# Modulation on TensorE and tap sums on VectorE in the opening of the filter stage

## The chip, the cores and the metric

The kernel runs on one core of a Trainium2 chip. The metric is the device time of one execution in microseconds (us), lower is better. A core has TensorE (PE; its weight loads are listed as PEld), VectorE (DVE), ScalarE (ACT), GpSimd (POOL) and SyncE (SP), whose queue issues nearly all DMA transfers here.

## The reference, cut to what matters

The model is two layers of a hybrid backbone. The change concerns what is computed before the loop over the layers: the spectra of the long-convolution filters, and the modulation (shift and scale) of the first layer.

```python
def hyena_filter_spectrum(L, p):
    ...                                            # z: (L, 33) position features
    h = jnp.sin(fq[0] * (z @ w1 + b1))             # 64 hidden units per layer
    h = jnp.sin(fq[1] * (h @ w2 + b2))
    h = (h @ w3).reshape(L, 2, HY_ORDER, D_HY)     # two directions, order 2, 512 channels
    h = h * jnp.exp(-t * deltas)[:, None, None, :]
    h_f, h_b = h[:, 0], h[:, 1]
    ...                                            # joined to 2L taps, divided by their absolute sum
    return jnp.fft.rfft(h_full, axis=0)

mod = jax.nn.silu(cond) @ p['w_ada'] + p['b_ada']  # (1024) @ (1024, 3072), for two streams
shift, scale, gate = jnp.split(mod[:, None, :], 3, axis=-1)
```

L is 1024 for the latents and 128 for the context; both lengths lie side by side in one axis of NT = 1152.

## The kernel before, in words

`filters` is the first large phase. It ends in a barrier of all engines, and the loop over the two layers, which takes most of the time, starts behind it. Every engine runs a list of its own, written out by hand, and waits on semaphores.

**The opening** comes first. TensorE applies w1 for both layers at once (`pre`, line 469), VectorE turns the result into angles within plus and minus pi (`reduce_and_sin`, lines 226 to 231: one operation from PSUM, two that round, three that subtract multiples of 2 pi, one that clamps), and ScalarE takes the sine (line 777). The same is done for w2 (line 475), whose rows for the two layers stand in one 128 x 128 block, so both layers pass the second angle reduction together. The hidden values are split into a high and a low float (`hid`), and six DMAs (lines 415 and 419) copy the halves so that each layer's values fill 128 partitions.

Beside this VectorE computes the first layer's modulation (`modulation`, line 589): 16 slices of 512 KB of `w_ada_first`, for each slice two multiply-and-reduce operations against the two streams' `condb`. ScalarE squares the eight slices of x as they land (line 770), GpSimd adds them up (line 757), and TensorE sums the result over the partitions (line 551); these sums normalise the first layer's input.

Then come the taps of the first **unit** (n = 0). There are four units, layer by order, and four blocks of 128 channels (ct) in each. For a block TensorE multiplies the hidden values by w3, once for each direction d (`hidden_to_taps`, line 491); VectorE multiplies by the decay (`decayed`, line 616); GpSimd forms the sum and the difference of the directions (`both_of`, lines 740 to 750); ScalarE adds up absolute values (`absolute`, line 798); VectorE folds the result (`folds`, lines 641 to 648); TensorE transposes it (`turn`, line 511), and ScalarE and VectorE read the transpose out as a high and a low part (`high_part`, line 808; `low_part`, lines 656 and 661). In the opening all four blocks go through the multiplication first, then all four through folds and transposes.

**The four passes** follow. Pass n runs 17 steps s; at each TensorE multiplies one matrix of the transform by the turned taps (`spectrum`, line 544; in steps 0, 2 and 8 with one more row first, line 541), and between the steps the taps of unit n + 1 are made in the same way: products in steps 2 to 9, folds and transposes in steps 9 to 14. In pass 0 the matrices come from the input and are split on the chip (lines 821 and 678, and stored to `split`); later passes load the split ones two steps ahead (line 354). SP also loads decays (line 343) and stores the spectra (lines 385 to 389). One DMA of 4608 KB copies x into `x_state[0]` (line 431); SP issues it at the end of the opening.

Of the kernel before, what the change touches and what calls it, by code (L numbers as in the profile page):

```python
# [8 lines left out]
ALU = mybir.AluOpType  # L9
ACT = mybir.ActivationFunctionType  # L10
# [213 lines left out]
def reduce_and_sin(dve, chain, pre, ang, cyc, bias, freq):  # L224

    chain(dve.tensor_scalar(ang.rearrange("p (c n) -> p c n", c=3), pre, bias, freq, ALU.add, ALU.mult))
    chain(dve.tensor_scalar(cyc, ang, 1.0 / (2 * math.pi), ROUNDER, ALU.mult, ALU.add))
    chain(dve.tensor_scalar(cyc, cyc, ROUNDER, None, ALU.subtract))
    for part in (TWO_PI_A, TWO_PI_B, TWO_PI_C):
        chain(dve.scalar_tensor_tensor(out=ang, in0=cyc, scalar=-part, in1=ang, op0=ALU.mult, op1=ALU.add))  # L230
    return dve.tensor_scalar(ang, ang, PI_IN, -PI_IN, ALU.min, ALU.max)


def filters(nc, A, ps, modn, cond_kept, ident, ones, sums, x_state, H_dram, Hp_dram, hinv, split):
# [10 lines left out]
    with phase(nc, "fspec") as ph:  # L245
        fpar = ph.sb("fpar", [P, 4])
        hid = [(ph.sb(f"h2h{l}", [P, NT], F32R), ph.sb(f"h2l{l}", [P, NT], F32R)) for l in range(DEPTH)]
# [8 lines left out]
        fold = ph.sb("fold", [P, 4, FOLD])  # L256
        xh = ph.sb("xh", [P, 4, NK, BR], F32R)
        xl = ph.sb("xl", [P, 4, NK, BR], F32R)
        xp = ph.sb("xp", [P, 2, BR])
        w1, w2 = (xp[0:rows, i, 0:DEPTH * HY_FFN].rearrange("p (d n) -> p d n", d=DEPTH) for i, rows in enumerate((HY_EMB, P)))  # L260
# [12 lines left out]
                 "din0", "din1", "ain0", "ain1", "ain2", "ada", "scond", "cst", "hpm", "hpo", "hpst", "w2z", "x", "cond",  # L273
                 "xsq", "xadd", "ssm", "quarter", "kept0", "kept1", "kept2", "spl0", "spl1", "spl2")
        S = {n: ph.sem(n) for n in names}
        s_dec, s_st, s_din = (S["dec0"], S["dec1"]), (S["st0"], S["st1"]), (S["din0"], S["din1"])
        s_ain = (S["ain0"], S["ain1"], S["ain2"])
        s_kept, s_spl = (S["kept0"], S["kept1"], S["kept2"]), (S["spl0"], S["spl1"], S["spl2"])
        s_xin = [ph.sem(f"xin{k}") for k in range(KD)]

        pre = ps[:, 2:5, 0:CH]
        spare = fold[:].rearrange("p a n -> p (a n)")[:, 0:NT]
        xs = (both[:, 2, 1], taps[:, 0, 0], taps[:, 0, 1], taps[:, 1, 0], taps[:, 1, 1], spare, taps[:, 0, 0], taps[:, 0, 1])
        condb = both[:, 3, :, 0:D_MODEL]
# [35 lines left out]
        with nc.Block() as block:  # L320
            @block.sync
            def _(sp):
# [6 lines left out]
                sp.wait_ge(S["w2z"], 1)  # L329
# [2765 lines left out]
```

## Time and profile before

| | us |
|---|---|
| median of 3 runs | 3572.03 (3568.73 to 3573.75) |
| the profiled execution's own time | 3573.18 |
| its span, first to last instruction | 3571.2 |
| TensorE busy in the span | 3278.7 (92%) |
| VectorE busy in the span | 1844.2 (52%) |

The profiled execution is 1.15 us above the median of the runs, and 1.98 us of it lie outside its span. Times in the views count from the span's start. The list of the costliest groups over the whole program is filled by the layer loop, so the opening is read from views of its own stretch: busy times by stretch, the groups of a stretch, and the timeline of single engines. A row of the timeline gives the start, the length, the engine, the line, the operation with its output and input tiles, the shape and the count; in brackets stands the idle time before it and what ended that. Rows of equal instructions that follow each other are merged, and a float32 matmul stands as two records (two passes over its columns).

### The profile page before, as it was taken

What the parts mean: (1) busy time and instruction counts of PE and PEld (TensorE: products, weight loads), DVE (VectorE), ACT (ScalarE), POOL (GpSimd) and SP (SyncE); (2) the same over time, 40 slices, a digit from 0 to 9 for tenths busy, and PEclk for the clock granted to TensorE, in tenths of its full rate; (3) what the DMA queues carried; (4) which work ended last, traced back from release to release, by engine and by line L of the source; (5) the groups of instructions that cost most, each with busy time, mean ns of one, the idle gap of its engine ahead of it and who ended that gap; (6) DMA issues with size and microseconds to landing.
All of it is one profiled execution on the core that took longest, in us unless ns stands there. A gap on an engine that the chain in (4) does not pass through costs nothing. (4 is left out here: it accounts for less than half of the span.)

```text
span 3571.2 us, 47830 instructions
## 1 busy us (share of the span) xinstructions
PE 3278.7 (92%) x18210; PEld 3030.5 (85%) x18210; DVE 1844.2 (52%) x2365; ACT 1084.1 (30%) x1722; POOL 804.7 (23%) x405
## 2 busy tenths in 40 slices
PE   2588889999999999988999799999999999988999
PEld 1366689899999999976899797999999999867999
DVE  7766342445444674268552332544545762387451
ACT  2244352444444112122221332444442112122211
POOL 3223021121222111122122221122122111112223
PEclk6689999999999999999999899999999999999999
DMA  6466543434434443376544523442443434466534
GB/s 208 153 196 212 188 161 126 115 98 126 129 97 119 157 166 125 124 240 214 180 160 148 181 90 116 130 132 89 125 129 123 162 137 141 162 204 209 188 132 165
DMA packets 226221, 540.86 MB, mean 151 GB/s; under 512 B 40180, under 2 KB 98293, under 8 KB 224662
## 3 DMA queue, kind: packets, MB, share of 16 engines
q1 hardware_dynamic: 219126, 513.19, 43.4%
q10 hardware_dynamic: 6912, 25.17, 2.8%
q8 instruction: 122, 2.00, 0.2%
q14 instruction: 61, 0.50, 0.0%
HBM read 403.05 MB, written 162.28 MB: 158 GB/s over the span
## 5 line engine op out<-in xcount | busy, mean ns | idle before, releaser
L2162 PE MATMUL ps<-hh,w_high 128*128 128x384 f32 x1152 | 412.6, 358 | 15.5 <-ACT attn_fout L2347 8.3
L2162 PE MATMUL ps<-hh,w_low 128*128 128x384 f32 x1152 | 389.2, 338 | 0.0
L2162 PE MATMUL ps<-hl,w_high 128*128 128x384 f32 x1152 | 388.4, 337 | 0.0
L1379 PE MATMUL ps<-hh,w_high 128*128 128x384 f32 x1344 | 310.4, 338 | 5.5 <-PEq L116 5.5
L1379 PE MATMUL ps<-hl,w_high 128*128 128x384 f32 x1344 | 306.3, 335 | 0.0
L1379 PE MATMUL ps<-hh,w_low 128*128 128x384 f32 x1344 | 306.0, 335 | 0.0
L2527 DVE TENSOR_REDUCE attn_nmax<-ps 128x1 f32<-128x1280 f32 x144 | 194.3, 1354 | 183.5 <-PE ps L2206 183.5
L2162 PEld LDWEIGHTS ps<-hh,w_high 128*128 128x128 f32 x1152 | 217.7, 189 | 39.3 <-ACT attn_fout L2347 16.1
L1379 PEld LDWEIGHTS ps<-hh,w_high 128*128 128x128 f32 x1344 | 240.0, 188 | 9.9 <-POOLq L1478 6.1
L1379 PEld LDWEIGHTS ps<-hl,w_high 128*128 128x128 f32 x1344 | 240.8, 189 | 0.0
L1379 PEld LDWEIGHTS ps<-hh,w_low 128*128 128x128 f32 x1344 | 240.5, 188 | 0.0
L2454 POOL TENSOR_TENSOR w_low<-w_raw,w_high 128x1024 fp32r<-128x1024 f32 x48 | 117.4, 2446 | 534.6 <-ACT w_high L2340 534.6
L2162 PEld LDWEIGHTS ps<-hl,w_high 128*128 128x128 f32 x1152 | 218.3, 189 | 0.0
L2162 PEld LDWEIGHTS ps<-hh,w_low 128*128 128x128 f32 x1152 | 217.6, 189 | 0.0
L2375 ACT ACTIVATE low<-ps,attn_nmax 128x1280 f32<-128x1280 f32 x144 | 176.8, 1228 | 60.8 <-DVE attn_nmax L2527 60.8
L2547 DVE TENSOR_TENSOR attn_wl<-ps,attn_wh 128x512 fp32r<-128x512 f32 (+2 forms) x200 | 117.1, 586 | 111.8 <-ACT attn_wh L2385 111.7
L1556 DVE TENSOR_TENSOR mixin_zg<-mixin_zg,mixin_yin 128x1152 f32<-128x1152 f32 x24 | 55.6, 2317 | 227.3 <-ACT mixin_zg L1445 227.3
L1839 POOL TENSOR_TENSOR conv_prod<-conv_prod 128x512 f32<-128x512 f32 x64 | 100.8, 1594 | 304.9 <-DVE conv_prod L1848 304.9
L2385 ACT CAST attn_wh<-ps 128x512 fp32r<-128x512 f32 (+2 forms) x200 | 101.2, 506 | 183.0 <-PE ps L2218 183.0
L2347 ACT ACTIVATE attn_fout<-ps 128x384 f32<-128x384 f32 x144 | 70.7, 491 | 270.6 <-PE ps L2162 269.9
L2686 PE MATMUL ps<-hh,branch_wh 128*128 128x384 f32 x576 | 132.7, 338 | 14.1 <-ACT branch_wh L2703 13.9
L2686 PE MATMUL ps<-hl,branch_wh 128*128 128x384 f32 x576 | 132.1, 337 | 0.0
(301 smaller groups left out, 7287.4 us busy)
## 6 DMA issues: line engine op xcount, KB each, us to landing
tables<-in_dft_conv SPq DMA_DIRECT2D x64, 512.0 KB, 4.0
gates<-attn_fout SPq DMA_DIRECT2D x144, 192.0 KB, 1.9
branch_gate<-gates SPq DMA_DIRECT2D x48, 576.0 KB, 4.1
w_raw<-in_w_mg ACTq DMA_DIRECT2D x48, 512.0 KB, 4.0
mixin_grow<-in_w_ada SPq DMA_DIRECT2D x48, 512.0 KB, 3.7
conv_dh<-tables SPq DMA_DIRECT2D x96, 256.0 KB, 2.8
conv_dl<-tables SPq DMA_DIRECT2D x96, 256.0 KB, 3.3
aux<-qk SPq DMA_DIRECT2D x80, 288.0 KB, 6.2
```

Source lines behind the costliest of these rows:

```text
L1379: last = pe.matmul(dst, w[:, b, k, :], x[:, k, cols], start=(k == 0 and n == 0), stop=(k == KD - 1 and n == 2))
L1556: dve.tensor_tensor(zg[:, i % 2], zg[:, i % 2], yin[:, i % 2], ALU.mult).then_inc(S["gated"], 1)
L1839: pool.tensor_tensor(prod[:, p % 2, 2 * b], prod[:, p % 2, 2 * b], prod[:, p % 2, 2 * b + 1], (ALU.subtract, ALU.add)[b]).then_inc(S["gp"], 1)
L2162: last = pe.matmul(ps[:, X_BANK, 0:CH], w[:, j % 2, k, :], x[:, k, (c % 3) * CH:(c % 3 + 1) * CH], start=(k == 0 and n == 0), stop=(k == K ...
L2347: nc.scalar.activation(fout[:, c % 2], ps[:, X_BANK, 0:CH], ACT.Tanh, scale=0.5).then_inc(S["fev"], 1)
L2375: nc.scalar.activation(dst[:, 0:n], flat[:, 1536 * c:1536 * c + n], ACT.Exp, bias=nmax[:, c:c + 1], accum_out=total[:, u % 2, c:c + 1]).th ...
L2385: nc.scalar.copy(weights(wh, u, at, cnt), ps[:, T_BANK, 0:cnt * P].rearrange("p (k c) -> p k c", c=P)).then_inc(S["wh"], 1)
L2454: pool.tensor_tensor(fwl[:, b], fraw[:], fwh[:, b].bitcast(F32), ALU.subtract).then_inc(S["flo"], 1)
L2527: dve.tensor_reduce(nmax[:, c:c + 1], flat[:, 1536 * c:1536 * c + n], AX_X, ALU.max, negate=True).then_inc(S["max"], 1)
L2547: dve.tensor_tensor(weights(wl, u, at, cnt), ps[:, T_BANK, 0:cnt * P].rearrange("p (k c) -> p k c", c=P), weights(wh, u, at, cnt).bitcast( ...
L2686: last = pe.matmul(dst, w[:, b, k, :], x[:, q, cols], start=(k == 0 and n == 0), stop=(k == CT - 1 and n == 2))
```

## The change

The opening is written anew; the passes keep their order.

- The second layer of the filter network runs per network layer, on 64 rows each (`second`). The w2 block is stored twice side by side, so that the result fills 128 partitions and the six copying DMAs go. Only layer 0's angles are reduced and put through the sine in the opening. Layer 1's raw angles are kept in `net`, and their reduction, sine and split stand in pass 0, steps 11 to 15, on VectorE and ScalarE.
- The modulation leaves VectorE. `w_ada` is loaded by rows, eight pieces of 1 MB, and TensorE multiplies each piece by the two columns of the activated condition (`modulation`, 4 matmuls of 512 columns with a weight of 128 x 2 per piece, 32 in all, accumulated in PSUM banks 0, 1, 6 and 7). ScalarE copies the two result rows out, TensorE transposes them in 16 pieces (`modulation_turn`), and ScalarE writes `modn`.
- In the opening VectorE forms the sums and differences of the directions itself (`sums_of`); GpSimd does it for units 1 to 3 as before. VectorE's blocks are now interleaved: folds of a block stand between the decays of later ones.
- SP loads x first, before w3 and `w_ada`; the first matmul waits for five DMAs instead of seven. The copy of x to `x_state[0]` becomes eight pieces, issued in pass 1, steps 4 to 11.

The order of TensorE's opening, before: both network layers, the sums of squares, then the products for the taps (the first of eight pairs and the first transposes are shown).

```order
L469 MATMUL ps<-fspec_both,fspec_xp 128x384 x3
L475 MATMUL ps<-fspec_both,fspec_xp 128x384 x3
L551 MATMUL ps<-ones,fspec_both 128x1 x9
L491 MATMUL ps<-fspec_h2h,fspec_w3s 128x384 x3
L491 MATMUL ps<-fspec_h2l,fspec_w3s 128x384 x3
...
L511 MATMUL ps<-ident,fspec_fold 128x128 x8
```

And now (`fspec_ada` is the loaded piece of w_ada, `fspec_condc` the two columns of the condition):

```order
L469 MATMUL ps<-fspec_both,fspec_xp 128x384 x3
L481 MATMUL ps<-fspec_both,fspec_xp 128x384 x3
L490 MATMUL ps<-fspec_ada,fspec_condc 2x512 x4
L481 MATMUL ps<-fspec_both,fspec_xp 128x384 x3
L490 MATMUL ps<-fspec_ada,fspec_condc 2x512 x16
L513 MATMUL ps<-fspec_h2h,fspec_w3s 128x384 x3
L513 MATMUL ps<-fspec_h2l,fspec_w3s 128x384 x3
L490 MATMUL ps<-fspec_ada,fspec_condc 2x512 x4
```

Five pieces of the modulation stand ahead of the first product for the taps, and one piece ahead of each of the next three; the sums of squares moved behind the fourth product.

VectorE around the second layer's angles in the opening, before (ISA is the multiply-and-reduce of the modulation):

```order
L226 TENSOR_SCALAR fspec_both<-ps,fspec_fpar 128x1152
L227 TENSOR_SCALAR fspec_both<-fspec_both 128x1152
L228 TENSOR_SCALAR fspec_both<-fspec_both 128x1152
L230 SCALAR_TENSOR_TENSOR fspec_both<-fspec_both 128x1152 x3
L231 TENSOR_SCALAR fspec_both<-fspec_both 128x1152
L599 TENSOR_TENSOR fspec_w3s<-fspec_w,fspec_w3s 64x1024
L604 TENSOR_TENSOR fspec_h2l<-fspec_both,fspec_h2h 128x1152
L589 ISA fspec_hout,modn<-fspec_araw,fspec_both 128x1024
```

And now, up to the first block's sum and difference (lines 734 and 735):

```order
L226 TENSOR_SCALAR fspec_both<-ps,fspec_fboth 128x1152
L231 TENSOR_SCALAR fspec_both<-fspec_both 128x1152
L232 TENSOR_SCALAR fspec_both<-fspec_both 128x1152
L238 SCALAR_TENSOR_TENSOR fspec_both<-fspec_both 128x1152 x3
L243 TENSOR_SCALAR fspec_both<-fspec_both 128x1152
L226 TENSOR_SCALAR fspec_net<-ps,fspec_fboth 128x1152
L639 TENSOR_TENSOR fspec_w3s<-fspec_w,fspec_w3s 64x1024
L644 TENSOR_TENSOR fspec_h2l<-fspec_both,fspec_h2h 128x1152
L656 TENSOR_TENSOR fspec_taps<-ps,fspec_decay 128x1152 x2
L731 MEMSET fspec_taps 128x2
L734 TENSOR_TENSOR fspec_both<-fspec_taps 128x1152
L735 TENSOR_TENSOR fspec_both<-fspec_taps 128x1152
```

No modulation stands on VectorE any more; layer 1's raw angles and GpSimd's former two operations do.

VectorE in pass 0 from step 12 on, before (`fspec_dl` is the low half of a transform matrix, `fspec_fold` a folded block):

```order
L678 TENSOR_TENSOR fspec_dl<-fspec_draw,fspec_dh 128x512
L656 TENSOR_TENSOR fspec_xl<-ps,fspec_xh 128x4x128 x2
L645 TENSOR_TENSOR fspec_araw<-fspec_both 128x511
L646 COPY fspec_araw<-fspec_araw 128x1
L648 TENSOR_TENSOR fspec_fold<-fspec_araw 128x256 x2
L678 TENSOR_TENSOR fspec_dl<-fspec_draw,fspec_dh 128x512
L661 COPY fspec_mid<-ps 1x128
L656 TENSOR_TENSOR fspec_xl<-ps,fspec_xh 128x4x128
```

And now:

```order
L720 TENSOR_TENSOR fspec_dl<-fspec_draw,fspec_dh 128x512
L698 TENSOR_TENSOR fspec_xl<-ps,fspec_xh 128x4x128 x2
L238 SCALAR_TENSOR_TENSOR fspec_net<-fspec_net 128x1152 x2
L685 TENSOR_TENSOR fspec_araw<-fspec_both 128x511
L686 COPY fspec_araw<-fspec_araw 128x1
L688 TENSOR_TENSOR fspec_fold<-fspec_araw 128x256 x2
L720 TENSOR_TENSOR fspec_dl<-fspec_draw,fspec_dh 128x512
L703 COPY fspec_mid<-ps 1x128
L698 TENSOR_TENSOR fspec_xl<-ps,fspec_xh 128x4x128
L238 SCALAR_TENSOR_TENSOR fspec_net<-fspec_net 128x1152
L243 TENSOR_SCALAR fspec_net<-fspec_net 128x1152
```

Four operations on layer 1's angles stand between the steps here, two more a step earlier.

The core of the diff, eight columns of indentation taken off:

```diff
-            sp.dma_start(w2[rows, l], A["w2"][l]).then_inc(S["net"], 16)
+            for d in range(2):
+                sp.dma_start(w2[rows, d], A["w2"][l]).then_inc(S["net2"], 16)
+            sp.dma_start(fboth[:, l], A["par"][l][:, a:b]).then_inc(S["net2"], 16)
+        sp.dma_start(condc[:], A["cond_cols"]).then_inc(S["ccol"], 16)
...
+        for k in range(KD):
+            load_x(k)
+        load_w3(0)
+        for k in range(5):
+            load_ada(k)
+        load_decay(0)
+        for k in range(5, KD):
+            load_ada(k)
+        load_decay(1)
...
-        sp.wait_ge(S["hi"], 1)
-        sp.wait_ge(S["lo"], 1)
-        for p in range(2):
-            for half in range(2):
-                sp.dma_start(hid[0][p][half * HY_FFN:(half + 1) * HY_FFN].bitcast(F32),
-                             hid[1][p][0:HY_FFN].bitcast(F32)).then_inc(S["dup"], 16)
-        sp.wait_ge(S["dup"], 64)
-        for p in range(2):
-            sp.dma_start(hid[1][p][0:HY_FFN].bitcast(F32), hid[1][p][HY_FFN:P].bitcast(F32)
-                         ).then_inc(S["dup"], 16)
...
-        sp.dma_start(x_state[0], A["x"]).then_inc(S["x"], 16)
...
+                if n == 1 and 4 <= s < 4 + KD:
+                    sp.dma_start(x_state[0, :, s - 4], A["x"][:, s - 4]).then_inc(S["x"], 16)
...
-        pe.wait_ge(S["net"], 112)
+        pe.wait_ge(S["net"], 80)
...
+        def second(l):
+            rows = slice(l * HY_FFN, (l + 1) * HY_FFN)
+            if l:
+                pe.wait_ge(S["raw"], 1)
+            else:
+                pe.wait_ge(S["net2"], 96)
+                pe.wait_ge(S["sin"], 1)
+            for c in range(3):
+                last = pe.matmul(pre[:, c, :], xp[rows, 1, 0:2 * HY_FFN], h1[rows, c * CH:(c + 1) * CH],
+                                 start=True, stop=True)
+            last.then_inc(S["pre"], 1)
+        def modulation(k):
+            if k == 0:
+                pe.wait_ge(S["scol"], 1)
+            pe.wait_ge(s_ain[k], 16)
+            for c, bank in enumerate(mod_banks):
+                last = pe.matmul(ps[0:2, bank, :], condc[:, k, :], ada[:, k, c], start=(k == 0), stop=(k == KD - 1))
+            last.then_inc(S["ada"], 1)
+        def modulation_turn():
+            pe.wait_ge(S["mrow"], 2)
+            for i in range(NA):
+                last = pe.transpose(ps[:, 0, 2 * i:2 * i + 2], mod_rows[i // 8][:, (i // 4) % 2, (i % 4) * P:(i % 4 + 1) * P],
+                                    ident[0:2, 0:2])
+            last.then_inc(S["mturn"], 1)
...
+        second(0)
+        modulation(0)
+        second(1)
+        for k in range(1, 5):
+            modulation(k)
+        hidden_to_taps(0, 0, 0)
+        modulation(5)
+        hidden_to_taps(0, 0, 1)
+        modulation(6)
+        hidden_to_taps(0, 1, 0)
+        modulation(7)
+        hidden_to_taps(0, 1, 1)
+        sums_of_squares()
+        for d in range(2):
+            hidden_to_taps(0, 2, d)
+        modulation_turn()
+        turns(0)
+        for d in range(2):
+            hidden_to_taps(0, 3, d)
+        for ct in range(1, CT):
+            turns(ct)
...
-        def modulation(i):
-            if i == 0:
-                dve.wait_ge(S["scond"], 1)
-            dve.wait_ge(s_ain[i % 3], 16 * (i // 3) + 16)
-            for st in range(2):
-                if 2 * i + st:
-                    dve.wait_ge(S["ada"], 2 * i + st)
-                dve.tensor_tensor_reduce(waste, araw[:, i % 3], condb[:, st], 1.0, 0.0, ALU.mult, ALU.add,
-                                         modn[:, i, st:st + 1]).then_inc(S["ada"], 1)
...
+        chain(angles(dve, pre, ang, fpar[:, 0:1], fpar[:, 2:3]))
+        cycles(dve, chain, ang, cyc)
+        without_cycles(dve, chain, ang, cyc, parts)
+        bounded(dve, ang).then_inc(S["ang"], 1)
+        dve.wait_ge(S["net2"], 96)
         dve.wait_ge(S["pre"], 2)
-        reduce_and_sin(dve, chain, pre, ang, cyc, fpar[:, 1:2], fpar[:, 3:4]).then_inc(S["ang"], 1)
+        angles(dve, pre, ang, fboth[:, 0, 1:2], fboth[:, 0, 3:4]).then_inc(S["raw"], 1)
+        dve.wait_ge(S["raw"], 1)
+        cycles(dve, chain, ang, cyc)
+        without_cycles(dve, chain, ang, cyc, parts)
+        bounded(dve, ang).then_inc(S["ang"], 1)
+        dve.wait_ge(S["pre"], 3)
+        angles(dve, pre, angle1, fboth[:, 1, 1:2], fboth[:, 1, 3:4]).then_inc(S["raw"], 1)
...
+            t = taps[:, ct % 2]
+            dve.tensor_tensor(both[:, ct, 0], t[:, 0], t[:, 1], ALU.add).then_inc(S["both"], 1)
+            dve.tensor_tensor(both[:, ct, 1], t[:, 0], t[:, 1], ALU.subtract).then_inc(S["both"], 1)
...
+        for ct in range(2):
+            for d in range(2):
+                decayed(0, ct, d)
+            sums_of(ct)
+        chain(dve.memset(once[1][:, 0:1], 0.0))
+        folds_of(0)
+        for d in range(2):
+            decayed(0, 2, d)
+        sums_of(2)
+        low_parts(0)
+        folds_of(1)
+        for d in range(2):
+            decayed(0, 3, d)
+        sums_of(3)
+        low_parts(1)
+        folds_of(2)
+        low_parts(2)
+        folds_of(3)
         for m in range(2):
             matrix_low(m)
-        for ct in range(CT):
-            for d in range(2):
-                decayed(0, ct, d)
-                modulation(6 + 2 * ct + d)
-        for i in range(14, NA):
-            modulation(i)
-        dve.wait_ge(S["ada"], 2 * NA)
-        chain(dve.memset(once[1][:, 0:1], 0.0))
-        for ct in range(CT):
-            for f in (0, 2):
-                folds(0, ct, f)
-                if f == 2:
-                    low_part(0, ct, 0)
-                    low_part(0, ct, 2)
-                    low_part(0, ct, 4)
+        low_parts(3)
...
+                    if n == 0 and s == 11:
+                        dve.wait_ge(S["raw"], 2)
+                        cycles(dve, chain, angle1, cycle1)
+                    if n == 0 and s == 12:
+                        without_cycles(dve, chain, angle1, cycle1, parts[0:2])
+                    if n == 0 and s == 13:
+                        without_cycles(dve, chain, angle1, cycle1, parts[2:3])
+                        bounded(dve, angle1).then_inc(S["ang"], 1)
                     if s == 15:
                         norms(n + 1)
+                    if n == 0 and s == 15:
+                        dve.wait_ge(S["hi"], 2)
+                        dve.tensor_tensor(hid[1][1][:], cycle1, hid[1][0][:].bitcast(F32), ALU.subtract).then_inc(S["lo"], 1)
...
-        for n in range(NU):
+        for n in range(1, NU):
...
+        squares(range(0, 4))
+        act.wait_ge(S["ang"], 1)
+        nc.scalar.activation(h1, ang, ACT.Sin).then_inc(S["sin"], 1)
+        squares(range(4, KD))
         w3_high(0)
-        squares((5, 6, 7))
+        act.wait_ge(S["ang"], 2)
+        nc.scalar.activation(h2, ang, ACT.Sin).then_inc(S["sin"], 1)
+        act.wait_ge(S["sin"], 2)
+        nc.scalar.copy(hid[0][0][:], h2).then_inc(S["hi"], 1)
...
+        for i, dst in enumerate(mod_rows):
+            bank = mod_banks[2 * i]
+            nc.scalar.copy(dst, ps[0:2, bank:bank + 2, :]).then_inc(S["mrow"], 1)
+        high_parts(0)
+        act.wait_ge(S["mturn"], 1)
+        nc.scalar.copy(modn[:], ps[:, 0, 0:2 * NA].rearrange("p (i s) -> p i s", s=2)).then_inc(S["modn"], 1)
...
+                    if n == 0 and s == 14:
+                        act.wait_ge(S["ang"], 3)
+                        nc.scalar.activation(cycle1, angle1, ACT.Sin).then_inc(S["sin"], 1)
+                        act.wait_ge(S["sin"], 3)
+                        nc.scalar.copy(hid[1][0][:], cycle1).then_inc(S["hi"], 1)
...
-    A["w_ada_first"] = ada[0, 0:2 * KD]
+    A["w_ada_rows"] = I["w_ada"][0, :, 0:2 * D_MODEL].reshape(KD, P, 2 * D_MODEL)
```

## Rows read from the trace of the kernel before

**Rows 1.** Groups of the opening on VectorE: count, busy us, mean ns, idle before

```profile
L589 DVE CUSTOM_DVE_ANT_0 fspec_hout<-fspec_araw,fspec_both 128x1024 f32<-128x1024 f32 x32 | 58.7, 1835 | 2.9 <-DMA fspec_araw<-in_w_ada_first 1.6
L230 DVE SCALAR_TENSOR_TENSOR fspec_both<-fspec_both 128x1152 f32<-128x1152 f32 x6 | 8.2, 1359 | 0.2
```

**Rows 2.** Stretch, length, busy of PE, PEld, DVE, ACT, POOL, PEclk, DMA share, GB/s

```profile
16.00:25.00 9.00, 0.00 (x0) 0.00 (x0) 8.86 (x7) 3.38 (x3) 3.79 (x1) 1.00 1.03 409
25.00:125.00 100.00, 29.53 (x83) 21.95 (x83) 92.05 (x100) 21.89 (x31) 45.82 (x18) 0.54 0.62 204
265.00:301.00 36.00, 28.82 (x127) 23.15 (x127) 30.34 (x45) 15.19 (x27) 17.50 (x9) 0.86 0.61 196
```

**Rows 3.** Timeline of TensorE from the start to pass 2

```profile
9.25 4.20 PE L469 MATMUL ps<-fspec_both,fspec_xp 33*128 33x384 f32 x6 [9.25 <-DMA fspec_xp<-in_w]
25.16 4.21 PE L475 MATMUL ps<-fspec_both,fspec_xp 128*128 128x384 f32 x6 [11.71 <-ACT fspec_both L777]
56.72 4.00 PE L551 MATMUL ps<-ones,fspec_both 128*128 128x1 f32 x18 [27.36 <-POOL fspec_both L757]
62.76 1.33 PE L491 MATMUL ps<-fspec_h2h,fspec_w3s 128*128 128x384 f32 x3 [2.04 <-DMA fspec_h2l<-fspec_h2l]
63.89 1.16 PE L491 MATMUL ps<-fspec_h2l,fspec_w3s 128*128 128x384 f32 x3
...
119.57 1.12 PE L511 MATMUL ps<-ident,fspec_fold 128*128 128x128 f32 x4 [16.73 <-DVE fspec_fold L648]
...
141.70 2.07 PE L541 MATMUL ps<-fspec_mid,fspec_sgn 1*128 1x512 f32 x2 [0.81 <-DVE fspec_mid L661]
...
147.27 1.91 PE L520 MATMUL ps<-fspec_xp,fspec_dp 128*128 128x512 f32 x2
148.98 1.27 PE L520 MATMUL ps<-fspec_xp,fspec_dp 128*128 128x512 f32 x2
...
236.78 1.09 PE L541 MATMUL ps<-fspec_mid,fspec_sgn 1*128 1x512 f32 x2 [0.26 <-issue]
...
239.29 2.73 PE L520 MATMUL ps<-fspec_xp,fspec_dp 128*128 128x512 f32 x6
```

**Rows 4.** Timeline of VectorE in the opening

```profile
13.58 1.48 DVE L226 TENSOR_SCALAR fspec_both<-ps,fspec_fpar 128x1152 f32<-128x1152 f32 x1 [9.25 <-PE ps L469]
15.09 0.76 DVE L227 TENSOR_SCALAR fspec_both<-fspec_both 128x1152 f32<-128x1152 f32 x1
...
20.86 3.05 DVE L231 TENSOR_SCALAR fspec_both<-fspec_both 128x1152 f32<-128x1152 f32 x1
...
77.51 1.35 DVE L616 TENSOR_TENSOR fspec_taps<-ps,fspec_decay 128x1152 f32<-128x1152 f32 x1
...
123.73 0.15 DVE L641 COPY fspec_araw<-fspec_both 128x2 f32<-128x2 f32 x1
...
127.29 0.69 DVE L656 TENSOR_TENSOR fspec_xl<-ps,fspec_xh 128x512 fp32r<-128x512 f32 x1 [0.24 <-ACT fspec_xh L808]
...
129.68 0.15 DVE L641 COPY fspec_araw<-fspec_both 128x2 f32<-128x2 f32 x1
```

**Rows 5.** Timeline of GpSimd, of ScalarE and of SP's queue in the opening

```profile
19.50 3.79 POOL L757 TENSOR_TENSOR fspec_both<-fspec_both,fspec_taps 128x1152 f32<-128x1152 f32 x1 [19.05 <-ACT fspec_taps L770]
...
23.94 1.16 ACT L777 ACTIVATE fspec_both<-fspec_both 128x1152 f32<-128x1152 f32 x1 [4.52 <-DVE fspec_both L231]
...
6.53 1.23 SPq L332 DMA_DIRECT2D fspec_xp<-in_w  x2
```

**Rows 6.** Timeline of VectorE and of ScalarE late in pass 0

```profile
227.83 0.69 DVE L678 TENSOR_TENSOR fspec_dl<-fspec_draw,fspec_dh 128x512 fp32r<-128x512 f32 x1 [0.97 <-ACT fspec_dh L821]
...
232.72 0.69 DVE L678 TENSOR_TENSOR fspec_dl<-fspec_draw,fspec_dh 128x512 fp32r<-128x512 f32 x1 [2.95 <-ACT fspec_dh L821]
...
233.06 0.59 ACT L808 CAST fspec_xh<-ps 128x512 fp32r<-128x512 f32 x1
```

**Rows 7.** A DMA issue of 100 to 150 us: count, KB, us to landing

```profile
x_state<-in_x SPq DMA_DIRECT2D x1, 4608.0 KB, 19.1
```

More of the change, by code:

```diff
@@ L221, with angles, cycles, without_cycles @@
 F_ORDER = tuple(range(8)) + (16,) + tuple(range(8, 16))
-def reduce_and_sin(dve, chain, pre, ang, cyc, bias, freq):
-    chain(dve.tensor_scalar(ang.rearrange("p (c n) -> p c n", c=3), pre, bias, freq, ALU.add, ALU.mult))
+def angles(dve, pre, ang, bias, freq):
+    return dve.tensor_scalar(ang.rearrange("p (c n) -> p c n", c=3), pre, bias, freq, ALU.add, ALU.mult)
+def cycles(dve, chain, ang, cyc):
     chain(dve.tensor_scalar(cyc, ang, 1.0 / (2 * math.pi), ROUNDER, ALU.mult, ALU.add))
     chain(dve.tensor_scalar(cyc, cyc, ROUNDER, None, ALU.subtract))
-    for part in (TWO_PI_A, TWO_PI_B, TWO_PI_C):
+def without_cycles(dve, chain, ang, cyc, parts):
+    for part in parts:
         chain(dve.scalar_tensor_tensor(out=ang, in0=cyc, scalar=-part, in1=ang, op0=ALU.mult, op1=ALU.add))
+def bounded(dve, ang):
     return dve.tensor_scalar(ang, ang, PI_IN, -PI_IN, ALU.min, ALU.max)
@@ L246, in filters @@
         fpar = ph.sb("fpar", [P, 4])
-        hid = [(ph.sb(f"h2h{l}", [P, NT], F32R), ph.sb(f"h2l{l}", [P, NT], F32R)) for l in range(DEPTH)]
+        fboth = ph.sb("fboth", [P, DEPTH, 4])
+        condc = ph.sb("condc", [P, KD, 2])
+        hid = [(ph.sb("h2h0", [P, NT], F32R), ph.sb("h2l0", [P, NT], F32R))]
+        with nc.sbuf_tensor("fspec_net", [P, 2, NT], F32) as net:
+            pass
+        hid.append((ph.sb("h2h1", [P, NT], F32R), ph.sb("h2l1", [P, NT], F32R)))
         w3 = ph.sb("w3", [P, CT, 2, P])
@@ L256, in filters @@
         fold = ph.sb("fold", [P, 4, FOLD])
+        with nc.sbuf_tensor("fspec_ada", [P, KD, NK, BR], F32) as ada:
+            pass
         xh = ph.sb("xh", [P, 4, NK, BR], F32R)
@@ L259, in filters @@
         xp = ph.sb("xp", [P, 2, BR])
-        w1, w2 = (xp[0:rows, i, 0:DEPTH * HY_FFN].rearrange("p (d n) -> p d n", d=DEPTH) for i, rows in enumerate((HY_EMB, P)))
+        w1, w2 = (xp[0:rows, i, 0:2 * HY_FFN].rearrange("p (d n) -> p d n", d=2) for i, rows in enumerate((HY_EMB, P)))
         mid = ph.sb("mid", [1, BR])
@@ L471, in _ @@
                 last.then_inc(S["pre"], 1)
-                pe.wait_ge(S["sin"], 1)
-                for c in range(3):
-                    last = pe.matmul(pre[:, c, :], xp[:, 1, 0:DEPTH * HY_FFN], h1[:, c * CH:(c + 1) * CH],
-                                     start=True, stop=True)
-                last.then_inc(S["pre"], 1)
+                def second(l):
[22 more added lines that the diff above has]
+                    last.then_inc(S["mturn"], 1)
                 def hidden_to_taps(n, ct, d):
@@ L652, in low_part @@
                     g = group(n, ct, f)
+                    if g == 0:
+                        dve.wait_ge(S["ada"], KD)
                     dve.wait_ge(S["evh"], g + 1)
@@ new lines, in folds_of, with low_parts @@
+                def folds_of(ct):
+                    for f in (0, 2):
+                        folds(0, ct, f)
+                def low_parts(ct):
+                    for f in (0, 2, 4):
+                        low_part(0, ct, f)
+                for ct in range(2):
[6 more added lines that the diff above has]
+                    decayed(0, 2, d)
```

133 lines of the change are left out of this document (54 added, 79 removed).

## The prediction

> **What bounds the kernel now.** I read the busy times by stretch first, then the groups, then the timelines of single engines. The change touches the filter stage alone. That stage ends in a barrier, so a microsecond lost or won in it is one of the total, and the question is when the first spectrum matmul starts (L541, 141.70), when pass 1 starts (236.78) [rows 3], and what happens in pass 1. In the opening VectorE is the bound: from 25 to 125 it is busy 92.05 of 100 us, TensorE 29.53 at a granted clock of 0.54 [rows 2]. Of VectorE's time the modulation is 58.7 [rows 1]. TensorE waits 16.73 us for the first folded block [rows 3]. In pass 0 VectorE has gaps (0.97 and 2.95 before its splits of matrices) [rows 6], and in pass 1 the DMA engines are at 0.61 [rows 2].
>
> **What goes.** Taking 58.7 off VectorE is worth that much only if nothing else is late. The work goes to TensorE: 8 pieces x 4 matmuls x 2 records of 512 columns. TensorE then is the opening's bound, and its clock decides. The clock's lower level, 1.2 GHz, took 0.855 us for a record of 512 columns (147.27 to 148.98 for two); the upper, 2.4 GHz, at most 0.46 (six in 2.73) [rows 3]. A piece is therefore 8 x 0.855 = 6.83 us at the low level and 3.64 at the high one; eight pieces are 54.7 or 29.1. No row shows a matmul of two weight columns. The nearest are thin ones: L469 with 33 rows filled TensorE from 9.25 to 13.45, and the next group, L475, still took 4.21 us, a low-level price; the single-column group at 56.72 and the pairs after it (1.33 and 1.16 for three records of 384) ran low too [rows 3]. I take the low level, and the high one is the first rival.
>
> TensorE's clock rules more than this kernel's rows say: the Trainium skill, page "TensorE: Matmul & The Clock Gate", Part 1 (what you observe), says that sustained matmul activity releases the throttle, without a condition on the width of the weights. By that rule the modulation would run at the high level, 29.1 us and not 54.7; L469 speaks against it, as far as 4.2 us can.
>
> **Opening, up to the modulation.** The first matmul waited until 9.25 for the last of seven DMAs, w2 being issued 6.53 to 7.76 [rows 3, 5]. It now waits for five; two issues at 0.6 each are 1.2 us, so the first angles start at 13.58 - 1.2 = 12.4 [rows 4]. The seven operations behind are as before: 0.76 for those with one input (L227), 1.36 for the three that subtract [rows 4, 1], 1.48 from PSUM. From 13.58 to the end of the clamp at 23.91 were 10.33, in which the clamp took 3.05 and not 0.76, as GpSimd's add L757 ran from 19.50 to 23.29 [rows 4, 5]. So 8.0 us without GpSimd, and some 2.3 to 2.5 for each add that falls beside it. Since x is loaded first now, the adds come earlier and more of them fall there: one to three. I take 2.5 adds, 6.2: the sine's input is ready at 12.4 + 8.0 + 6.2 = 26.6 (22.9 to 28). The sine takes 1.16 (23.94 to TensorE's start at 25.16) [rows 5, 3]: 27.8.
>
> TensorE: second(0) 4.2 to 32.0; first piece 6.8 to 38.8; second(1) 4.2 to 43.0; four pieces 27.3 to 70.3. The first product for the taps started at 62.76 before [rows 3]; it now starts 7.5 us later. Four products of 2.3 (62.76 to 65.05) [rows 3] with three pieces between them are 9.2 + 20.5 = 29.7, to 100.0. The loads don't hold this up: x, w3 and the first piece are about 6.3 MB, some 16 us at the 409 GB/s that ran from 16 to 25 [rows 2], so there by 25 to 27, and every later megabyte takes about 3 us where TensorE takes 6.8. The sums of squares (4.0) [rows 3] come behind and lie beside VectorE's work.
>
> **From the fourth product to the spectrum.** VectorE's operations: a decay 1.4 (L616, 1.35, from PSUM); the sum and difference of a block 2.9 (two of 1.36, and starts); a block's folds 3.3 and low parts 2.6 (the period of a block is 129.68 - 123.73 = 5.95, the low parts begin at 127.29 after a wait of 0.24) [rows 4, 1]. GpSimd's former sums went on beside VectorE; four of 2.9 now stand in its list. In order: decay, sums, folds of block 0, decay, wait of 2.5 for the next product, decay, sums: 1.4 + 2.9 + 3.3 + 1.4 + 2.5 + 1.4 + 2.9 = 15.8. The modulation's 16 transposes stand ahead of the first turn: thin matmuls were 4.00 / 18 = 0.22 each [rows 3], 3.6; with the turn's 1.12 [rows 3] and ScalarE's high part (0.59 [rows 6], 0.8 with its start) 5.5, while VectorE has 4.3 to do, so 1.3 of waiting; low parts 2.5: 19.6. Folds, decay, product, decay, sums, low parts: 3.3 + 1.4 + 2.5 + 1.4 + 2.9 + 2.6 = 14.1, to 33.7. One whole block 5.95: 39.6. Folds 3.3, two matrix halves (0.69 each [rows 6]) of which 0.8 is not covered by the wait for the turn, the last low parts 2.1: 45.8. The spectrum starts at 100.0 + 45.8 = 145.8, against 141.70: **+4.0**.
>
> **Layer 1's angles in pass 0.** VectorE gets 2 x 0.76 + 3 x 1.36 + 0.76 = 6.4 us [rows 4, 1] between steps 11 and 13: 1.5 and 2.7 ahead of the gap of 0.97, so it is 3.3 late there, then 2.1 in the gap of 2.95 [rows 6], which leaves the next split 2.3 late. ScalarE has a sine and a cast, 1.16 each [rows 5], ahead of the high part at 233.06 [rows 6], so the next unit's first transposes come through just behind. Pass 1 starts **+2.6** later (0 if TensorE's own work covers it, 4 if sine and cast add).
>
> **x in eight pieces in pass 1.** The 4608 KB took 19.1 us where little else was loaded [rows 7], 2.4 a piece; now they stand in SP's queue ahead of later loads and stores of pass 1, where from 265 to 301 the share is 0.61, so 14 of 36 us are free [rows 2]. Eight pieces are 19 us of transfers. The nearest row for what excess costs is the share itself: 5 us too much in such a stretch, and loads run two steps ahead. I take **+2.0** (0 to 5).
>
> **Sum.** 4.0 + 2.6 + 2.0 = +8.6 on the profiled execution's 3573.18 gives 3581.8; that execution is 1.15 above the median of 3572.03, so 3580.6, say **3581** against the median.
>
> **Rivals.** *The clock rises in the modulation.* The first piece runs half at the low level (5.1), second(1) and the rest at the high one: 27.8 + 4.2 + 5.1 + 2.1 + 4 x 3.64 = 53.8; four products of 1.2 and three pieces: 15.7, to 69.5; VectorE's 45.8, to 115.3. That is 26.4 earlier, and with the 4.6 of the passes 21.8 less: 3573.18 - 21.8 - 1.15 = 3550, faster. For it: TensorE is filled without a gap for over 20 us, by 128 rows, where L469 had 33 and only 4.2 us. Against: only two of 128 columns work, and no thin group of the opening is followed by a fast one [rows 3]. Chance 0.34.
>
> *The side costs don't arise.* One add of GpSimd beside the angles (-3.8), and x fits between the loads of pass 1 (-2.0): 8.6 - 5.8 = +2.8, 3575, no change to be told. The DMA share of 0.61 speaks for it, x being loaded earlier against it. Chance 0.18.
>
> *x holds up the split matrices.* If the pieces and their place in SP's queue make TensorE wait for `split` in each of eight steps, the time of the excess comes whole: 19 us of transfers less the few us that are free at the loads' own moments, +11 instead of +2: 3590, slower. It decides as soon as a load is later than the two steps that it is ahead (a step of pass 0 is 95.1 / 17 = 5.6 us, between the two L541 of [rows 3]). The change doing nothing at all is excluded: 58.7 us leave the engine that bounds the opening. Chance 0.08.
>
> **How the numbers follow.** The forecast has 0.40, with a range of its own from 3573 to 3589 (one to three adds: -4 to +1.2; pass 0: -2.6 to +1.4; x: -2 to +3). A measurement of this kernel tells about 0.2%, 7 us, from no change; of the forecast's 0.40 about 0.10 lies below 3579. So faster 0.34, same 0.18 + 0.10 = 0.28, slower 0.30 + 0.08 = 0.38. The range of 8 in 10 must take in the fast clock with its own spread and leaves out a tenth on either side: 3544 to 3589.
>
> **What would show it.** In the profile after: the modulation's records (L490) start 0.855 us apart from 32 to 100 at a granted clock of 0.5 (right), or 0.43 to 0.46 apart at 1.0 (the first rival); the sine of layer 0 starts at 26.6 with two or three rounding or subtracting operations stretched by GpSimd; the first L541 at 146; the gaps before the late splits of pass 0 are gone and pass 1 starts 6 to 7 us later than 236.78; TensorE shows a few short waits for split matrices in pass 1 (long ones in every step: the third rival; none: the second). I am wrong above all if TensorE's clock is not low in the modulation, and in the sum if VectorE waits for products longer than 2.5 us between its decays.

## The result

The changed kernel takes 3553.13 us (3549.25 to 3555.12), the kernel before 3572.89 beside it: a ratio of 0.9949, with an interval of 0.9937 to 0.9961. It is faster by 0.5%. The prediction said 3581, slower, with a range of 3544 to 3589; the time lies in the range, on the side of the first rival (3550).

The profiled execution took 3549.25, its span 3547.8. Against the span of 3571.2 before, the 23.4 us came from these parts; the bounds are the first L541 (now L565) of each pass and the first matmul of the layer loop.

| part | before | after | difference |
|---|---|---|---|
| opening, to the first spectrum matmul | 141.70 | 111.97 | -29.73 |
| pass 0 | 95.08 | 95.43 | +0.35 |
| pass 1 | 77.20 | 74.80 | -2.40 |
| pass 2 | 74.34 | 72.26 | -2.08 |
| pass 3 and the barrier | 55.44 | 54.66 | -0.78 |
| layer loop | 3127.4 | 3138.7 | +11.3 |

The opening by stretch; columns as in [rows 2]. The clock column also reads 1.00 ahead of the trace's first clock record, which comes at 35.62, though the matmuls there run at the low pace; up to there go by the pace of the matmul records:

```profile
25.00:40.00 15.00, 13.37 (x23) 3.96 (x24) 9.31 (x4) 6.31 (x6) 13.59 (x5) 1.00 1.01 388
40.00:60.00 20.00, 20.00 (x54) 5.25 (x53) 10.36 (x9) 2.31 (x2) 0.00 (x0) 1.00 0.68 275
60.00:80.00 20.00, 14.06 (x61) 8.22 (x59) 13.09 (x21) 8.62 (x11) 0.00 (x0) 0.83 0.34 111
```

From 40 to 60 TensorE is busy 20.00 of 20 us at a granted clock of 1.00, which is the 2.4 GHz level; VectorE, busy 92.05 of 100 us before [rows 2], is busy 10.36 of these 20. TensorE's timeline, answering to [rows 3] (start, length, engine, line, tiles, shape, count):

```profile
7.90 4.21 PE L469 MATMUL ps<-fspec_both,fspec_xp 33*128 33x384 f32 x6 [7.90 <-DMA fspec_fpar<-in_par]
26.31 4.17 PE L481 MATMUL ps<-fspec_both,fspec_xp 64*128 64x384 f32 x6 [14.20 <-ACT fspec_both L848]
30.81 5.97 PE L490 MATMUL ps<-fspec_ada,fspec_condc 128*2 128x512 f32 x8 [0.33 <-DMA fspec_ada<-in_w_ada_rows]
36.71 2.20 PE L481 MATMUL ps<-fspec_both,fspec_xp 64*128 64x384 f32 x6
38.84 13.89 PE L490 MATMUL ps<-fspec_ada,fspec_condc 128*2 128x512 f32 x32
52.66 0.81 PE L513 MATMUL ps<-fspec_h2h,fspec_w3s 128*128 128x384 f32 x3
...
53.94 3.59 PE L490 MATMUL ps<-fspec_ada,fspec_condc 128*2 128x512 f32 x8
...
58.71 3.60 PE L490 MATMUL ps<-fspec_ada,fspec_condc 128*2 128x512 f32 x8
...
63.48 3.60 PE L490 MATMUL ps<-fspec_ada,fspec_condc 128*2 128x512 f32 x8
...
77.32 1.33 PE L513 MATMUL ps<-fspec_h2h,fspec_w3s 128*128 128x384 f32 x3 [5.94 <-DVE fspec_taps L656]
...
111.97 2.07 PE L565 MATMUL ps<-fspec_mid,fspec_sgn 1*128 1x512 f32 x2 [0.78 <-DVE fspec_mid L703]
```

The first piece of the modulation (eight records) still takes 5.97; the next four pieces take 13.89, which is 0.434 a record. The eight pieces together take 30.65. The second layer, 4.17 at 26.31, takes 2.20 at 36.71. So the clock rose during the first piece (the record at 35.62), while TensorE ran nothing but weights of 128 rows by 2 columns. It fell (the record at 73.17) in the gap of 5.94 in which TensorE waited for VectorE, and the product at 77.32 takes 1.33 again.

### The profile page after: what moved, and what is told of

Same layout as the page of the kernel before. It is cut to its first block and busy times, and to the rows that moved or that the text cites. A ratio compares the mean times of both kernels' runs of the same rounds, so it can differ in the third digit from the quotient of the medians.

```text
span 3547.8 us, 47938 instructions
## 1 busy us (share of the span) xinstructions
PE 3302.7 (93%) x18296; PEld 3031.0 (85%) x18296; DVE 1805.6 (51%) x2320; ACT 1088.3 (31%) x1728; POOL 774.3 (22%) x393
## 5 line engine op out<-in xcount | busy, mean ns | idle before, releaser
L2247 PE MATMUL ps<-hh,w_high 128*128 128x384 f32 x1152 | 412.6, 358 | 15.5 <-ACT attn_fout L2432 8.3
```

Source lines behind the costliest of these rows:

```text
L2247: last = pe.matmul(ps[:, X_BANK, 0:CH], w[:, j % 2, k, :], x[:, k, (c % 3) * CH:(c % 3 + 1) * CH], start=(k == 0 and n == 0), stop=(k == K ...
```

## The experiments

All lengths of passes and stages below are differences of starts in the traces.

**Rows or columns (e1).** Three quarters of each modulation matmul's rows are left out, which keeps its two columns, its length and its count:

```diff
-  last = pe.matmul(ps[0:2, bank, :], condc[:, k, :], ada[:, k, c], ...)
+  last = pe.matmul(ps[0:2, bank, :], condc[0:32, k, :], ada[0:32, k, c], ...)
```

> The changed kernel, but each modulation matmul contracts only 32 of its 128 rows (so three quarters of the modulation's sum are left out); everything else is as changed. Theory A (TensorE's clock follows how many rows work, and the two columns of the weights don't matter): the records of L490 stay 0.855 us apart at the low level, the first product for the taps starts near 69 to 70 and not at 52.66, the first spectrum near 143 to 146, and the total is 3580 to 3584, what the prediction gave. Rival B (only the share of time that TensorE is filled counts): the clock rises as in the changed kernel, the spectrum starts near 112, 3549 to 3555 in total.

Measured: 3587.9, beside 3569.5 for the kernel before. TensorE's timeline of this kernel:

```profile
30.49 6.98 PE L490 MATMUL ps<-fspec_ada,fspec_condc 32*2 32x512 f32 x8
37.40 4.21 PE L481 MATMUL ps<-fspec_both,fspec_xp 64*128 64x384 f32 x6
41.54 27.46 PE L490 MATMUL ps<-fspec_ada,fspec_condc 32*2 32x512 f32 x32
68.93 1.33 PE L513 MATMUL ps<-fspec_h2h,fspec_w3s 128*128 128x384 f32 x3
...
142.25 2.07 PE L565 MATMUL ps<-fspec_mid,fspec_sgn 1*128 1x512 f32 x2 [0.77 <-DVE fspec_mid L703]
```

The same number of records, with no gap in 38 us, stayed at 27.46 / 32 = 0.858, and the first clock record of this trace, up to the high level, comes at 147.09, behind the first spectrum matmul. That is theory A, on one trace of each kernel: TensorE was filled as fully as in the changed kernel, and only the rows differed. Where between 32 and 128 rows the clock begins to rise, no run shows. e1 is also the case that the prediction's sum was made for, and that sum held there: first product 70.3 forecast and 68.93 measured, spectrum 145.8 and 142.25. The clock's level is thus worth 142.25 - 111.97 = 30.3 us in the opening. The total was 4 us above the expected 3580 to 3584; the layer loop took 3144.6, on which more now.

**Where the layer loop lost 11 us.** Its work is the same, and most of the loss is in one stage of each layer, in which a loop runs over the attention heads. The first of four heads is written out ahead of the loop, and the loop runs three rounds. In front of the last two rounds in each layer TensorE stood still. This row of TensorE's waits over the layer loop (line waited for: us in total, times, longest) is there after, and no such row before:

```profile
PE ps L2278 <- issue: 7.1, 4, 1.8
```

In the timeline of layer 1 the two places are these:

```profile
873.29 1.08 PE L2278 MATMUL ps<-attn_kh,attn_qs 128*128 128x512 f32 x4 [1.75 <-issue]
...
1001.91 1.43 PE L2278 MATMUL ps<-attn_kh,attn_qs 128*128 128x512 f32 x6 [1.81 <-issue]
```

"Issue" is a wait that no other engine or DMA ended. The DMA queues tell more. In the last rounds of the heads' loop (880 to 1120 after, 915 to 1155 before) the answer for the changed kernel has the row

```profile
q8 instruction: 14, 0.23, 0.4%
```

14 loads of instructions; the answer for the kernel before has no such row there. From one head's transposes to the next one's (L2145 before, L2230 after), which stand late in a round, layer 1 shows:

| | first head | round 1 | round 2 | round 3 |
|---|---|---|---|---|
| before: length in us, instruction loads | 115.3, 6 | 126.4, 6 | 126.5, 1 | 126.5, 0 |
| after: length in us, instruction loads | 115.3, 6 | 126.4, 6 | 128.6, 9 | 128.6, 9 |

The loss is in the two rounds with more loads, 2.1 us in each, and layer 2 has the same counts. So in the kernel before the loop's instructions were loaded in round 1 and hardly at all in rounds 2 and 3; in the changed kernel they were loaded in all three. TensorE's list is longer by 174 instructions ahead of that loop (86 matmul records by the page, x18296 and not x18210, as many weight loads, and two waits in the built program), so the loop starts further on in the list. Two kernels move it: one puts 85 instructions more into the changed kernel (e2, and again in four runs as e10), one puts 174 into the kernel before (e5).

```diff
                last.then_inc(S["pre"], 1)
+               for _ in range(170):        # 348, on the kernel before
+                   pe.wait_ge(S["net"], 80)
```

> The changed kernel with 170 waits more in TensorE's list behind the first layer, on a semaphore that has long arrived (85 instructions in the built program), in an idle stretch of 14 us. Theory A (the 11 us that the layer loop gives back are loads of TensorE's instructions: its head loop now spans one block of instructions more than before and is fetched anew in every round): the instruction loads in the later rounds of the head loop go, the four stalls of 1.8 us before the first matmul of a head go, and the total is 3538 to 3546. Rival B (the loop is slower for another reason: memory traffic, the clock's phase, where the stage ends): the stalls stay and the total is 3549 to 3555.

> The kernel before with 348 waits more in TensorE's list (174 instructions in the built program, about as many as the change adds), between the first and the second network layer, where TensorE idles for 11.7 us. Theory A (where the head loop lies in TensorE's instructions decides whether it is fetched anew in every round): the loop over the layers takes 3137 to 3147 us and not 3127.4, with some 31 instruction loads in each layer's head rounds and not 12 or 13, and the total is 3579 to 3592. Rival B (the changed kernel's loop is slower for what the change computes or where it leaves data): nothing moves, 3568 to 3575.

> The kernel of e2_pad170 once more, in several rounds against the kernel before. Theory A (the place of the head loop in TensorE's instructions is worth 6 to 9 us, and the rest of the loop only varies): 3538 to 3548, the head stages of both layers 702 to 705 us. Rival B (the 3537.7 of the single look was an accident): 3549 to 3555, head stages of 706 to 709.

Measured: the changed kernel with the longer list took 3537.7 in a single run, and 3542.84 (3541.88 to 3543.29) in four, a ratio of 0.9921 (0.9904 to 0.9938). The kernel before with the longer list took 3571.88 in a single run, inside the spread of the kernel before beside it (3558.64 to 3573.74, median 3569.73). By the total that is rival B; theory A's 3579 to 3592 was wrong, and so was its 3137 to 3147 for the layer loop, which took 3131.2 against 3127.4. The loads came as theory A said. In the trace the two head stages are 6.2 us longer than before (table below), and the passes are 4.7 shorter, which hid it in the total. Its row of TensorE's waits in front of the heads became that of the changed kernel:

```profile
PE ps L2195 <- issue: 6.4, 4, 1.7
```

So did its DMA queues in the last rounds of the heads' loop, 910 to 1150:

```profile
q8 instruction: 14, 0.23, 0.4%
```

The head stage with the projection behind it, from a layer's first transpose of L2145 (L2230 after) to its first matmul of L1392 (L1477), in us:

| kernel | instruction loads, first head and rounds 1 to 3, each layer | layer 1 | layer 2 |
|---|---|---|---|
| before | 6, 6, 1, 0 | 702.9 | 704.3 |
| e2, e10 (changed, longer list) | 6, 6, 1, 0 | 702.9, 704.2 | 704.3, 704.3 |
| changed | 6, 6, 9, 9 | 707.0 | 708.3 |
| e5 (before, longer list) | 6, 6, 9, 9 | 706.8 | 706.6 |
| e1, e3, e4, e6 (changed, list as long) | 6, 6, 9, 9 | 706.4 to 708.1 | 706.5 to 708.0 |

No kernel without the late loads is above 704.4 (e7 to e9 below included), none with them is under 706.4; rounds 2 and 3 take 126.5 in every kernel without and 128.1 to 129.9 in every kernel with. So 8.1 of the 11.3 us are this. The other 3.2 are spread over the other stages, which differ by more between executions of one kernel (the loop of e2 took 3123.7, that of e10, the same kernel, 3133.5). That these loads hang on how many instructions stand ahead of the loop is shown; how the instruction memory is divided isn't.

**GpSimd's adds (e3).** GpSimd waits for the second angle reduction before its first add:

```diff
+  pool.wait_ge(S["ang"], 2)
   for k in range(1, KD):
```

> The changed kernel, but GpSimd's seven adds of the squares wait until the second angle reduction is done, so that none holds VectorE there. Theory A (TensorE's first modulation waits for its load at 30.8, and the five pieces ahead of the first product set the opening): both reductions take 8.0 us instead of 12.7 and 13.4, but the first product starts at 52 to 53 as before and the spectrum at 111 to 113. Rival B (the holds lie on the path, as the prediction's sum had them): product and spectrum come 4 to 9 us earlier, 3540 to 3546 in total.

Measured: 3556.92 in a single run. VectorE's timeline in the first reduction of the changed kernel:

```profile
15.33 6.55 DVE L238 SCALAR_TENSOR_TENSOR fspec_both<-fspec_both 128x1152 f32<-128x1152 f32 x3
21.91 3.05 DVE L243 TENSOR_SCALAR fspec_both<-fspec_both 128x1152 f32<-128x1152 f32 x1
```

And in e3:

```profile
15.29 4.14 DVE L238 SCALAR_TENSOR_TENSOR fspec_both<-fspec_both 128x1152 f32<-128x1152 f32 x3
19.47 0.76 DVE L243 TENSOR_SCALAR fspec_both<-fspec_both 128x1152 f32<-128x1152 f32 x1
```

The holds are real (4.7 us in the first reduction, 5.3 in the second) and worth almost nothing: the sine starts at 20.27 and not at 25.00, but TensorE waits for its first piece of w_ada until 29.50, and the first product comes at 51.16 and not 52.66, the spectrum at 110.95. That is just outside theory A's figures and far from the 4 to 9 us of rival B; e2, e4 and e10, with the holds, have the spectrum at 110.65 to 111.54. Five pieces stand in front of that product whatever VectorE does.

**The copy of x (e4).** One DMA at the end of the opening, as before:

```diff
+  sp.dma_start(x_state[0], A["x"]).then_inc(S["x"], 16)
   for n in range(NU):
...
-  if n == 1 and 4 <= s < 4 + KD:
-      sp.dma_start(x_state[0, :, s - 4], A["x"][:, s - 4]).then_inc(S["x"], 16)
```

> The changed kernel, but x is copied by one DMA of 4608 KB at the end of the opening, as in the kernel before, and not in eight pieces in pass 1. Theory A (the prediction's term of +2.0): pass 1 takes 72 to 73.5 us and not 74.8. Rival B (the pieces cost nothing, for the transfers of pass 1 have room): pass 1 stays within 0.7 us of 74.8, and the copy delays what is loaded at the start of pass 0 by 0 to 3 us.

Measured: 3546.94 in a single run. Passes 0 and 1 of the changed kernel (columns as in [rows 2]):

```profile
111.97:207.40 95.43, 72.11 (x286) 54.43 (x286) 63.16 (x107) 38.74 (x70) 23.07 (x12) 0.83 0.53 168
207.40:282.20 74.80, 64.22 (x287) 49.92 (x286) 52.08 (x89) 31.28 (x55) 23.60 (x12) 0.93 0.80 272
```

And of e4:

```profile
110.65:207.91 97.26, 72.84 (x286) 54.85 (x286) 64.95 (x110) 39.25 (x71) 23.07 (x12) 0.82 0.54 174
207.91:280.79 72.88, 63.72 (x287) 49.89 (x286) 50.47 (x86) 31.18 (x55) 23.65 (x12) 0.93 0.64 209
```

The two traces agree with the forecast: at the same granted clock pass 1 is 1.9 us longer with the pieces, and the share of the DMA engines goes from 0.64 to 0.80. The other traces don't confirm it:

| pass 1 | granted clock 0.93 | 0.91 | 0.89 |
|---|---|---|---|
| with the eight pieces | 74.80 (changed), 75.22 (e10) | 74.97 (e1), 75.11 (e3), 77.10 (e8), 78.12 (e6) | 77.83 (e2), 78.23 (e7), 78.70 (e9) |
| without | 72.88 (e4) | 77.20 (before), 75.91 (e5) | |

e2 and e10 are one kernel and 2.6 us apart, and at 0.91 the passes without pieces are no shorter. So a cost of about 2 us is possible and not shown. Nor is a cost of the single copy: pass 0 is 1.8 us longer in e4 (97.26), but e1 and e3, without that copy, have 97.12 and 96.82. From the first spectrum matmul to the layer loop e4 took 297.5 and the changed kernel 297.2, so to move the copy is worth nothing that these runs can tell.

**Layer 1's angles.** Three places: the opening, where VectorE waited 6.06 us (e6, on the changed kernel), and step 0 of pass 0, behind or ahead of a low part that waits for ScalarE (e8 and e9, on the kernel of e7).

> The changed kernel, but layer 1's angles are reduced in the opening, right behind the low half of layer 0's hidden values, where VectorE waited 6.06 us for the first product; nothing of them is left on VectorE between steps 11 and 13 of pass 0. Theory A (the prediction's term of +2.6): pass 0 takes 92 to 93.5 us and not 95.4, the opening grows by 0 to 1 us. Rival B (TensorE's own work covers them): pass 0 stays at 94.5 to 96, total within 2 us of the changed kernel's.

> The kernel of e7_reorder_pad, but VectorE reduces layer 1's angles in step 0 of pass 0, where it then waited 8.52 us for ScalarE, and the sine, cast and low half follow in steps 2 and 3. Theory A (what layer 1's angles cost is their place behind the last splits of pass 0, not their 6.4 us of work): pass 0 takes 91 to 93 us and not 95.7, the total is 3521 to 3526. Rival B (the time comes back in pass 1, whose loads are issued earlier and meet the pieces of x): pass 0 is shorter and pass 1 longer by as much, 3526 to 3530.

> The kernel of e8_layer1_step0, but the reduction of layer 1's angles stands one place earlier on VectorE, ahead of the low part that waited 8.13 us for ScalarE and not behind it. Theory A (the cost of layer 1's angles is their place alone: behind that wait they held up a fold for which TensorE waited 4.93): pass 0 takes 91 to 93 us, against 99.3 in e8 and 95.7 in e7, and the total is 3520 to 3527. Rival B (the place makes no difference, pass 0 is long for another reason): pass 0 stays above 95 us.

Measured: e6 3546.06 in a single run. Passes 0 and 1 of e6 (columns as in [rows 2]):

```profile
110.18:201.78 91.60, 71.24 (x286) 54.05 (x287) 57.68 (x102) 39.09 (x71) 23.08 (x12) 0.83 0.52 172
201.78:279.90 78.12, 64.52 (x286) 50.71 (x287) 51.58 (x88) 30.62 (x55) 23.61 (x12) 0.91 0.77 264
```

Pass 0 is 3.8 us shorter than the changed kernel's, more than theory A said, and pass 1 is 3.3 longer, so both passes together win 0.5. Whether the move lengthens pass 1 isn't told: e2, with the changed kernel's passes, has 77.83 there.

e7, with the angles in steps 11 to 13, has 95.69 in pass 0; e8 has 99.34, and 3533.68 (3526.13 to 3534.50) in all, so both theories on it fell. In its trace TensorE has a wait that e7 has not:

```profile
113.67 1.12 PE L535 MATMUL ps<-ident,fspec_fold 128*128 128x128 f32 x4 [4.93 <-DVE fspec_fold L675]
```

The gap of 8 us that I had meant to fill ends in a low part; the six operations stood behind it, in front of the next fold. One place earlier (e9) pass 0 takes 92.91 and the total is 3524.78. At a granted clock of 0.82 to 0.83 in e6, e7, e9 and the changed kernel, the same 6.4 us of work cost pass 0 2.8 (e9 to e7) and 3.8 us (e6 to the changed kernel) in its late place. What is left of that in the total isn't shown: e7's runs reach from 3524.61 to 3529.78, e9's from 3524.13 to 3531.09.

**A better order (e7).** With the adds on VectorE, VectorE's blocks following the products one by one, the first product behind two pieces and not five, and the longer list (TensorE's part is shown):

```diff
+  second(0)
+  second(1)
+  modulation(0)
+  for k in range(1, KD):
+      modulation(k)
+      hidden_to_taps(0, (k - 1) // 2, (k - 1) % 2)
+      if k == 4:
+          sums_of_squares()
+  hidden_to_taps(0, 3, 1)
+  modulation_turn()
```

> The changed kernel with the 170 waits, GpSimd's seven adds put on VectorE where it waits for TensorE and ScalarE, and another order in TensorE's opening: both second layers first, then two pieces of the modulation ahead of the first product and one piece ahead of each further one; VectorE's decays, sums and folds follow the products one by one. Theory A (behind the loads the opening is set by VectorE, 45 us from the first product on, which five pieces ahead of that product kept waiting): the first product starts at 41 to 44, the first spectrum at 96 to 101, the total is 3522 to 3528. Rival B (the modulation must be done before the turns, and its loads set it): spectrum at 108 to 112, 3535 to 3540.

Measured: 3527.78 (3524.61 to 3529.78), a ratio of 0.9894 (0.9871 to 0.9917); with layer 1's angles moved as in e9, 3524.78 (3524.13 to 3531.09), 0.9877 (0.9858 to 0.9897). TensorE's timeline of e7:

```profile
31.67 8.66 PE L492 MATMUL ps<-fspec_ada,fspec_condc 128*2 128x512 f32 x16
40.74 0.80 PE L515 MATMUL ps<-fspec_h2h,fspec_w3s 128*128 128x384 f32 x3 [0.40 <-DVE fspec_w3s L640]
...
96.51 1.22 PE L567 MATMUL ps<-fspec_mid,fspec_sgn 1*128 1x512 f32 x1 [0.78 <-DVE fspec_mid L707]
```

The product comes 11.9 us earlier than in the changed kernel and the spectrum 15.5. Against e10, which has the longer list too, the spectrum is 14.5 us earlier (110.99 there) and the total 15.1 lower. Which of the other edits brought it is not separated. Both kernels beat the changed one, and the kernel before by 1.1 to 1.2%.

## Why the prediction was wrong

**The step that failed** is the choice of the clock's level for the modulation. I took the low one, 54.7 us for eight pieces, since the nearest rows were L469 (33 rows, low) and other thin groups [rows 3]; the clock rose and they took 30.65. "Thin" mixed two things. L469 has few rows; the modulation has few columns and all 128 rows. The changed kernel and e1 differ in rows alone, and lie on either side. The rival that I gave 0.34 had the argument for it ("by 128 rows, where L469 had 33"), and I weighed it below the two columns, for which no row stood.

The reading of L469 failed as well. I took the low price of L475 (4.21) as a sign that L469 had not lifted the clock, but 11.71 us of idle time lie between them [rows 3], and in the changed kernel the clock fell within a gap of 5.94. The trace of the kernel before had a better sign, which the prediction doesn't use: its first clock record, at the high level, comes at 30.00, right behind L475, whose weights have 128 rows; behind L469 there is none.

The Trainium skill, page "TensorE: Matmul & The Clock Gate", Part 1, says that sustained matmul activity releases the throttle. The changed kernel agrees (0.434 us a record from 38.84 on); e1 differs, as 38 us of matmuls without a gap, with 32 rows and 64 in the second layer, left it where it was. The measurement decides: here the rule as stated held for the one and not for the other.

**The rest of the sum, by its terms.** The sum ends at 145.8, which is 4.1 above 141.70 and not 4.0; nothing hangs on that. At the low level it was 3.5 us too long (e1), at the high one 3.3 (115.3 forecast, 111.97 measured). GpSimd's holds were 6.2 in the forecast and 4.7 in the first reduction, but they also fell in the second (5.3), which I had not counted, and e3 shows that they lay beside a wait for w_ada. I had the load there by 25 to 27; it was at 29.5 to 30.8.

The terms of the passes are not settled. Layer 1's angles were forecast at +2.6, and pass 0 alone is 2.8 to 3.8 longer with them in their late place (e9, e6), so that term's size holds there. The pieces of x, forecast at +2.0, cost 1.9 between two traces (e4) and nothing between others. Yet the passes from the first spectrum matmul to the layer loop took 297.2, where the profiled execution of the kernel before took 302.1. That gain isn't the change's either: e5, which has the passes of before, took 297.4, and e2 and e10, which have those of the changed kernel, 301.0 and 297.4. So the 4.9 us that the four passes seem to have won are no larger than what two executions of the same passes differ by; the granted clock (0.91 in pass 2 before, 0.93 in e5) goes with part of it.

The layer loop was not in the sum at all. It took back 8.1 us by the instruction loads in its head rounds, and 3.2 that are no more than variation. The rival's 3550 came near 3553 because its errors cancel: its opening was 3.3 too long, it charged 4.6 to the passes, which showed 4.9 less, and it left out the loop's 11.3. It was right for the clock, and by luck for the rest.

## What to carry to other kernels

Before a price is taken from the "nearest" row, ask along which dimension it is near: rows, columns and time of a matmul are three, and one run with only one of them changed decides. Work that goes to an idle TensorE can pay twice, since it can lift the clock for what comes next; read the pace of the equal records before and behind it (4.17 and 2.20 here). When a stage far from the edit changes its time, compare that stage's own length and the loads of instructions in it over several kernels before any term of the edit is blamed. And a difference of 2 us between two traces is no price while one kernel's own traces differ by 2.6 there.

## What the runs showed of the hardware that was not expected

- Weights of 128 rows and 2 columns lifted TensorE's granted clock (0.434 us for a record of 512 columns); 32 rows by 2 columns, with no more gaps, did not in 38 us (0.858).
- A loop of TensorE (858 instructions in the built program, and a weight load more for each of its 760 matmuls) had 6, 1 and 0 instruction loads in its three rounds, or 6, 9 and 9, by what stood ahead of it: 174 instructions made the difference, and 85 more undid it. Rounds 2 and 3 took 126.5 us without the late loads, and 128.1 to 129.9 with them.
- GpSimd's adds beside VectorE's operations stretched the three subtractions to 6.55 us from 4.14, and the clamp to 3.05 from 0.76. The forecast had this from one row; e3, which moves only the adds, shows it.
